# Accumulators that signal each column half, and a VectorE that adds the residual and takes the statistics half by half

**Trace summary.** One profiled execution on the slowest core, in us unless ns is written; L12 is line 12 of the kernel. 1 busy time (PEld: TensorE's weight loads), 2 busy tenths in 40 slices (PEclk: granted clock), 3 DMA queues, 4 the chain that ended last, 5 costly groups with the idle time before them and its releaser, 6 DMA issues.

```text
span 2758.1 us, 36937 instructions
## 1 busy us (share of the span) xinstructions
PE 2502.3 (91%) x14502; PEld 1711.1 (62%) x14502; DVE 1483.9 (54%) x2412; ACT 483.5 (18%) x918; POOL 120.5 (4%) x134
## 2 busy tenths in 40 slices
PE   7999999999999999997999789999998987877776
PEld 7997777999899588985766433333333763333233
DVE  6767554876876568766888723222225443112113
ACT  0003324100100231002221011111110532111111
POOL 1000000000000000003221100000000000000000
PEclk9999999999999998998999989999999998788888
DMA  7567643555556654564224579999997427999997
GB/s 251 188 221 270 236 135 102 180 184 195 170 184 212 251 177 166 183 257 128 61 61 160 221 303 422 422 422 422 422 422 303 174 81 327 422 422 422 422 422 308
DMA packets 234145, 712.29 MB, mean 258 GB/s; under 512 B 12645, under 2 KB 134517, under 8 KB 178624
## 3 DMA queue, kind: packets, MB, share of 16 engines
q1 hardware_dynamic: 223328, 676.37, 63.6%
q0 software_dynamic: 9856, 32.16, 3.3%
q10 hardware_dynamic: 864, 2.40, 0.2%
HBM read 708.69 MB, written 2.20 MB: 258 GB/s over the span
## 4 chain that ended last, share of the span: by engine, by line
PE 64%; DMA 23%; DVE 8%; issue 3%; ACT 1%; SPq 1%; POOL 0%; ACTq 0%; DVEq 0%; POOLq 0%
PE work L851 48%; PE acc L851 14%; DMA ring<-in_moe_down 12%; DMA ring<-in_moe_up 9%; PE work L867 2%; DMA ring<-in_ffn_w_in 1%; DMA ring<-in_ada_w 1%; SPq L711 1%; DVE stats L2286 0%; DVE scratch L2479 0%; DVE rows_h L2303 0%; DVE ring_parts L2146 0%; DVE scratch L2477 0%; DMA rows_x<-in_x 0%; DVE stats L2252 0%
## 5 line engine op out<-in xcount | busy, mean ns | idle before, releaser
L851 PE MATMUL work<-ring,scratch 128*64 128x512 f32 (+1 forms) x3008 | 560.2, 647 | 103.3 <-DMA ring<-in_moe_up 61.2
L851 PE MATMUL work<-rows_h_parts,ring_parts 128*128 128x256 f32 x3072 | 551.6, 286 | 18.2 <-DVE ring_parts L2139 8.4
L851 PEld LDWEIGHTS work<-rows_h_parts,ring_parts 128*128 128x128 f32 x3072 | 478.3, 195 | 22.7 <-issue 10.0
L851 PEld LDWEIGHTS work<-ring,scratch 128*64 128x64 f32 (+1 forms) x3008 | 146.6, 127 | 493.6 <-issue 283.8
L851 PE MATMUL work<-cols_x_parts,ring_parts 128*128 128x256 f32 x1536 | 415.3, 286 | 0.0
L2139 DVE TENSOR_TENSOR ring_parts<-ring,ring_parts 128x2048 fp32r<-128x2048 f32 x132 | 302.6, 2292 | 4.5
L851 PEld LDWEIGHTS work<-cols_x_parts,ring_parts 128*128 128x128 f32 x1536 | 288.1, 195 | 1.6
L851 PE MATMUL acc<-ring_parts,rows_h_parts 128*128 128x512 f32 x896 | 264.3, 391 | 0.0
L2688 DVE COPY scratch<-work 128x512 f32<-128x512 f32 x32 | 22.1, 691 | 368.8 <-PE work L851 368.8
L851 PE MATMUL work<-scratch 128*128 128x256 f32 (+4 forms) x1040 | 199.1, 379 | 6.4 <-issue 4.2
L851 PEld LDWEIGHTS acc<-ring_parts,rows_h_parts 128*128 128x128 f32 x896 | 165.1, 188 | 33.2 <-issue 1.0
(11 more groups left out here) (293 smaller groups left out, 2944.3 us busy)
## 6 DMA issues: line engine op xcount, KB each, us to landing
ring<-in_moe_down SPq DMA_DIRECT2D x128, 1024.0 KB, 25.9
ring<-in_moe_up SPq DMA_DIRECT2D x127, 1024.0 KB, 26.3
ring<-in_moe_gate SPq DMA_DIRECT2D x121, 1024.0 KB, 24.9
ring<-in_ffn_w_in SPq DMA_DIRECT2D x88, 1024.0 KB, 6.2
ring<-in_ada_w SPq DMA_DIRECT2D x48, 1024.0 KB, 9.5
ring<-in_ffn_w_out SPq DMA_DIRECT2D x44, 1024.0 KB, 6.0
ring<-in_xa_wkv SPq DMA_DIRECT2D x16, 1024.0 KB, 6.6
ring<-in_da_w_qkv SPq DMA_DIRECT2D x12, 1024.0 KB, 7.0
```

The lines of the kernel that those rows point to most:

```text
L851: ins = nc.tensor.matmul(o, lhsT, rhs, start=start, stop=stop, **kw)
```

**Timings so far.**

| | before |
|---|---|
| time, median of 3 runs | 2759.11 us (2756.96 to 2761.08) |
| the profiled execution | 2759.9 us, its span 2758.1 us |
| TensorE matmul busy | 2502.3 us (91%) |
| VectorE busy | 1483.9 us (54%) |
| ScalarE busy | 483.5 us (18%) |
| TensorE's granted clock over the span | 0.954 |
| chain that ended last | PE 64%, DMA 23%, DVE 8%, issue 3% |

**Computes.**

```python
for i in range(DEPTH):                        # first block
    x = layer_norm(a * x + 0.5 * swiglu_ffn(x, ffn_w_in[i, 0], ffn_w_out[i, 0]), ln_g[i, 0], ln_b[i, 0])
    h = diff_attention(x, ...) if i == 0 else pool_mixer(x, ...)
    x = layer_norm(a * x + h, ln_g[i, 1], ln_b[i, 1])
    x = layer_norm(a * x + memory_cross_attention(x, mem, ...), ln_g[i, 2], ln_b[i, 2])
    x = layer_norm(a * x + 0.5 * swiglu_ffn(x, ffn_w_in[i, 1], ffn_w_out[i, 1]), ln_g[i, 3], ln_b[i, 3])
...
for layer in range(DEPTH):                    # second block: hyena, then sliding-window attention
    ...
    lat = lat + mod_l[2] * y_l                # y_l: the mixer's product
    h_l = rms_norm(lat, norm2_w[layer]) * (1.0 + mod_l[4]) + mod_l[3]
    lat = lat + mod_l[5] * expert_choice_ffn(h_l, ...)
    ...                                       # in layer 0 the same for the context stream
return rms_norm(lat, final_norm_w)
```

**Modification.** Every matmul that completes a column half now raises `acc_full`, so it counts four per stage, not two. In the last step of the feed-forward product the order of the matmuls is changed so that the first half of a tile gets all its sums before the second half. `layer_norm` waits for half 0, adds it, takes its statistics, and then does the same for half 1; `acc_read` is still raised once per tile, by the addition of half 1. `mix` multiplies and adds half by half, in instructions of 512 columns in place of 1024. The norm behind the pool mixer (`prepare`) waits for both halves as before.

```diff
@@ -918,7 +918,7 @@
                                 continue
                             fin = kk == KB - 1
                             mm(acc[:, 2 * j + cb, :], x(kk, j), w[:, k, :], kk == 0, fin,
-                               acc_full if fin and cb == 1 else None, done=int(last and k == 3))
+                               acc_full if fin else None, done=int(last and k == 3))
 
             def split_done(stage, k):
                 pe.wait_ge(split_ready, plan[stage].splits + k + 1)
@@ -1012,7 +1012,7 @@
                                     kk = 4 * half + k
                                     fin = bool(wp and kk == KB - 1)
                                     mm(acc[:, 2 * j + cb, :], xs[xp][:, kk, c], ws[wp][:, k, :],
-                                       kk == 0 and not wp and not xp, fin, acc_full if fin and cb == 1 else None,
+                                       kk == 0 and not wp and not xp, fin, acc_full if fin else None,
                                        done=2 * int(bool(wp and j == NT - 1 and k == 3)))
 
             def out_product(stage):
@@ -1050,17 +1050,16 @@
                         read_out(pe, first_tile + h, tmore)
                     split(3 * u + 4 if not last else 3 * FSTEPS - 1, smore)
                     high, low = parts(n, 2)
-                    order = [(h, j) for h in range(2) for j in range(NT)]
+                    order = [(h, j, half) for h in range(2) for j in range(NT) for half in range(2)]
                     if last:
-                        order = [(h, j) for j in range(NT) for h in range(2)]
-                    for h, j in order:
-                        for half in range(2):
-                            final = last and h == 1 and half == 1
-                            b, c = (2 * u + h) % 4, slice(half * 512, half * 512 + 512)
-                            mm_split(acc[:, 2 * j + half, :],
-                                     (gated_high[:, b, j * P:(j + 1) * P], gated_low[:, b, j * P:(j + 1) * P]),
-                                     (high[:, h, c], low[:, h, c]), u == 0 and h == 0, last and h == 1,
-                                     acc_full if final else None, done=2 * int(h == 1 and j == NT - 1 and half == 1))
+                        order = [(h, j, half) for j in range(NT) for half in range(2) for h in range(2)]
+                    for h, j, half in order:
+                        final = last and h == 1
+                        b, c = (2 * u + h) % 4, slice(half * 512, half * 512 + 512)
+                        mm_split(acc[:, 2 * j + half, :],
+                                 (gated_high[:, b, j * P:(j + 1) * P], gated_low[:, b, j * P:(j + 1) * P]),
+                                 (high[:, h, c], low[:, h, c]), u == 0 and h == 0, final,
+                                 acc_full if final else None, done=2 * int(h == 1 and j == NT - 1 and half == 1))
 
                 def run(events, tb, lb, it, tper, lper):
                     tmore = 0 if it is None else it * (tper // 4)
@@ -1611,10 +1610,10 @@
             for j in range(NT):
                 for g in range(4):
                     for a in range(2):
-                        fin = g == 3 and a == 1
+                        fin = g % 2 == 1 and a == 1
                         mm(acc[:, 2 * j + g // 2, (g % 2) * 256:(g % 2) * 256 + 256],
                            pooled[:, 2 * g + a, j * P:(j + 1) * P], w[:, 2 * g + a, :], a == 0, a == 1,
-                           acc_full if fin else None, done=int(fin and j == NT - 1))
+                           acc_full if fin else None, done=int(g == 3 and fin and j == NT - 1))
             memory_values(1, 1)
             ada(2)
             cross_attention(1)
@@ -2237,19 +2236,24 @@
 
                 at, use = plan[stage], plan[acc_stage].acc
                 for j in range(NT):
-                    dve.wait_ge(acc_full, NT * use + j + 1)
                     if prepare is not None:
+                        dve.wait_ge(acc_full, 2 * (NT * use + j + 1))
                         prepare(j)
-                    else:
-                        for h in range(2):
-                            x = rows_x[:, j, h * 512:(h + 1) * 512]
-                            ins = nc.vector.scalar_tensor_tensor(out=x, in0=x, scalar=x_scale, in1=acc[:, 2 * j + h, :],
-                                                                 op0=ALU.mult, op1=ALU.add)
-                        ins.then_inc(acc_read, 1)
-                        dve.wait_ge(acc_read, NT * use + j + 1)
                     x = rows_x[:, j, :]
                     for h in range(2):
-                        step(nc.vector.bn_stats(stats[:, j, h, :], rows_x[:, j, h * 512:(h + 1) * 512]))
+                        half = rows_x[:, j, h * 512:(h + 1) * 512]
+                        if prepare is None:
+
+                            dve.wait_ge(acc_full, 2 * (NT * use + j) + h + 1)
+                            ins = nc.vector.scalar_tensor_tensor(out=half, in0=half, scalar=x_scale, in1=acc[:, 2 * j + h, :],
+                                                                 op0=ALU.mult, op1=ALU.add)
+                            if h:
+                                ins.then_inc(acc_read, 1)
+                                dve.wait_ge(acc_read, NT * use + j + 1)
+                            else:
+                                step(ins)
+                                step.settle()
+                        step(nc.vector.bn_stats(stats[:, j, h, :], half))
                     step.settle()
                     step(nc.vector.bn_aggr(mean_var[:, j, :], stats[:, j, :, :]))
                     step.settle()
@@ -2598,12 +2602,18 @@
 
                 def mix(i, scale):
                     at, j = plan[name(i // NT)], i % NT
-                    dve.wait_ge(acc_full, NT * at.acc + j + 1)
                     step.settle()
-                    nc.vector.tensor_tensor(mix_tmp, acc[:, 2 * j:2 * j + 2, :].rearrange("p a c -> p (a c)"), scale,
-                                            ALU.mult).then_inc(acc_read, 1)
-                    dve.wait_ge(acc_read, NT * at.acc + j + 1)
-                    step(nc.vector.tensor_tensor(rows_x[:, i, :], rows_x[:, i, :], mix_tmp, ALU.add))
+                    for h in range(2):
+                        c = slice(h * 512, h * 512 + 512)
+                        dve.wait_ge(acc_full, 2 * (NT * at.acc + j) + h + 1)
+                        ins = nc.vector.tensor_tensor(mix_tmp[:, c], acc[:, 2 * j + h, :], scale[:, c], ALU.mult)
+                        if h:
+                            ins.then_inc(acc_read, 1)
+                            dve.wait_ge(acc_read, NT * at.acc + j + 1)
+                        else:
+                            step(ins)
+                            step.settle()
+                        step(nc.vector.tensor_tensor(rows_x[:, i, c], rows_x[:, i, c], mix_tmp[:, c], ALU.add))
                     step.settle()
 
                 return mix
```

**Estimate beforehand.** The prediction put TensorE's own work and DMA on the chain for 87% of the span, VectorE for 8%. Its terms, -2.3 + 0.2 - 1.1 - 0.4 = -3.6 us, gave 2755.6 us, range 2751.5 to 2759.5.

**Effect.** New time over old: 0.9973, so close to no change.

| | before | after |
|---|---|---|
| median of 10 runs each | 2760.2 us (2756.96 to 2764.09) | 2752.88 us (2748.84 to 2755.45) |
| ratio after / before | | 0.9973, 95% interval 0.9964 to 0.9983 |
| the profiled execution | 2759.9 us, span 2758.1 us | 2752.63 us, span 2750.8 us |
| TensorE matmul busy | 2502.3 us | 2492.2 us |
| VectorE busy | 1483.9 us | 1487.0 us |

The kernel became faster by 7.3 us, by the ratio by 4.7 to 9.9 us. The likeliest case of the forecast was 2755.6 us, a gain of 3.6 us.

The account below looks back on a forecast made before the run.

Parts of the forecast that it names:

- the likeliest class: For the whole kernel: a time within 0.2% of the time before, chance 0.67.
- Who waits for a norm: Two layer norms, behind the first and the fourth feed-forward, hold TensorE up; gain 1.1 us, twice, counted as -2.3 us.
- The other norms hide behind products: Behind the other norms TensorE has products to do, or VectorE comes late; the last cross attention's norm pays +0.2 us.
- The size of the two feed-forward norms: Behind first and fourth feed-forward: half 0 complete 1.4 us earlier, less drains of 0.1 us per tile, 1.1 us gained each.
- The mixes: Last tile's product and addition ahead of the first and second expert stages: half done earlier, -1.1 us at each.
- later release of the accumulator: Ahead of the first expert stage: release after three half instructions, near 2.0 us instead of 1.24 us, +0.7 us.
- The sum is ... -3.6 us: Over the whole kernel: -2.3 + 0.2 - 1.1 - 0.4 = -3.6 us, with the gain let through the DMA-bound expert stages.

**Why the prediction held its range and missed half of the gain.**

The forecast was 2755.6 us, a gain of 3.6 us, in a range of 2751.5 to 2759.5 us, with a chance of 0.67 for a change within 0.2% and 0.25 for faster. Measured were 2752.88 us and a gain of 7.3 us, or 0.27%: inside the range, but not in the likeliest class, and twice the forecast gain.

**The main cause.** Two things add up. The first is the one forecast: the change shortens VectorE's part of the chain by 3.4 us in the two traces. The rest comes from TensorE's clock: its 14502 matmuls took 2492.2 us after and 2502.3 us before, and TensorE was busy at the lower clock for 149.7 us after and 171.5 us before. (Not all of the 10.1 us count: 5.6 us lie in the second expert stage, which waits for its weights anyway, 307.70 us busy before and 302.05 us after in a stretch of 397 us both times.)

That a good part of the clock's gain hangs on one place was seen with other kernels. With the halves in one single norm, the one behind the fourth feed-forward, the kernel was 6.6 us faster than before (3.0 to 10.2 us), though TensorE's wait there shrank by 1.3 us only. With 2.3 us of waiting added at that place to the kernel before, the time did not rise (ratio 0.9996, 0.9984 to 1.0008), though the interval just reaches the 2.3 us. The rest of the change, without that norm, was 2.8 us faster (0 to 5.8 us). So at that place it counts not only how long TensorE waits but also when it starts again.

The traces offer a mechanism. In nine profiles, one of each kernel, a restart 4.9 us or more ahead of the clock's rise went with no fall of the clock in the hyena stage that follows (205.2 to 205.8 us), and one 3.1 to 4.3 us ahead of it with one to three falls to 1.2 GHz behind the stage's gaps of 2.9 us (206.0 to 209.6 us). The shift of the restart shows in them too: less the part handed on from the restart before it, the restart lies 1.7 to 2.0 us ahead with the wait of before, 3.0 to 3.2 us ahead with the wait shortened by 1.3 us, and 2.9 us ahead with the added delay. That these falls make the times of the other, unprofiled runs is inferred and not shown. For it: 13 of 29 runs of the kernel before took over 2763.5 us and none of the 12 with the added delay. Against it as the whole account: the profiled run with three falls was a short one (2757.91 us), three falls cost only 4.4 us, and the profiles of the kernel before and after have no fall there at all.

**Who waits for a norm: the places right, the row misread.** The prediction said that the norms behind the first and the fourth feed-forward hold TensorE up, and took for it a row of waits for the layer norm's last operation (9.8 us, 2 times). Looked at by window, both of those waits lie behind the last cross attention, where the change gains nothing; TensorE's waits behind the two feed-forwards stand under other operations, and shrank from 3.2 to 2.3 us and from 18.1 to 16.8 us. The chain in order of time had the right places, and the sum was built on it. The other norms hide behind products, as was said: TensorE passes the other feed-forward norms at the same distance from the product before them (702.21 us less 691.20 us after, 704.35 us less 693.36 us before, both 11.0 us).

**The size of the two feed-forward norms: right within 0.3 us.** Forecast -1.1 us each; -0.85 us behind the first and -1.3 us behind the fourth. (The forecast's sum counted the two as -2.3 us; two times 1.1 us is 2.2 us.)

**The mixes and the later release of the accumulator: right.** Forecast -1.1, -1.1 and +0.7 us; in the traces -1.1, -1.1 and +0.8 us. The mix in halves alone took 2760.03 us, 2.8 us under the kernel before (+0.6 to -6.1 us).

**The step that failed: "The sum is ... -3.6 us", with nothing else moving.** The prediction added up the waits and took TensorE's own stretches as fixed. That the time stayed inside the range is in part luck: the range named no term for the clock, and the clock brought about half of the gain. The stretches were not fixed: the same 94 matmuls of the first expert took 20.55 us at a granted clock of 0.85 before and 17.59 us at 1.00 after. The page before showed the clock's dips in its row by slices and a kernel whose three runs differed by 4 us, and the sum had no term for either. The Trainium skill (TensorE: Matmul & The Clock Gate, part "The HAM clock gate") says that the clock follows the engine's recent activity and that the watch on it runs freely and "doesn't reset when your kernel starts". The traces agree: in nine of them the restart behind the last cross attention lies anywhere from 2.8 to 6.0 us ahead of the clock's rise. By that rule a shift of a restart can change the time by more or less than its own length; with 2.25 us of delay added the time did not rise.

**What made the order matter.** With the old order of the matmuls half 0 is complete 0.7 us before half 1 and not 1.4 us, and the kernel was about 5 us slower than the whole change by the ratios, where the waits alone give 1.4 us; with nearly 4 us of uncertainty either way the excess is not shown. The new order without VectorE's halves gave nothing (ratio 0.9996, 0.9985 to 1.0008). Restart and clock would fit this pair too, since the old order makes that restart 0.6 us earlier and not 1.3 us; that was seen in one profile (two falls) and not tested by itself.

**What stays open.** How the clock's part is shared out, and whether the falls in the hyena stage are what the halves behind the fourth feed-forward take away. Of the ten runs of the kernel before that stand beside the ten after the change, one took over 2763.5 us, so the 7.3 us between those medians are not the hyena stage's falls alone. The two traces have other gains, 1.9 us behind the first feed-forward and 3.0 us at the first expert, and losses of 1.5 and 2.3 us elsewhere. The 1.9 us may belong to the halves behind the first feed-forward: the clock falls there in none of the three profiles that have them with the new order of the matmuls, and in five of the other six. But the sixth, with TensorE's signals and the new order alone, has no fall either. The first expert's 64 matmuls took 13.95 us in six of the nine profiles (among them two of kernels with none of VectorE's halves) and 16.9, 16.5 and 15.3 us in those of the kernel before, of the change without the one norm and of the change with the old order. That fits a shift of the restart as well as the chance of the run, and was not tested by itself. The halves in the layer norms without those in the mixes measured -9.4 us (-6.1 to -13 us), more than the whole change; the intervals overlap. And the kernel before itself moved: 2760.2, 2760.45 and 2762.7 us in the three sets of runs, so that only ratios within a set compare well.

**What to carry to other kernels.**

Overlapping the first half of a reduction with the second half's matmuls pays once per place where the engine really waits, here about 1.1 us at four of the nine places that the change touches, and costs about 0.1 to 0.2 us per tile everywhere else and an accumulator that is released 0.8 us later. Read a row of waits with the window it comes from before a sum rests on it. Where a stage has regular gaps of TensorE, the time of the restart ahead of it may be worth more than the wait itself: look at the clock row, compare the spread of the runs and not only their median, and try a small delay of the restart before believing that a shorter or longer wait explains a change of a few microseconds.

**What the runs showed of the hardware that was not expected.**

- Twelve added VectorE copies, 2.25 us on the chain ahead of TensorE's restart behind the fourth feed-forward, left the median at 2760.89 us with the kernel before at 2762.7 us; none of the 12 runs took over 2763.5 us, where 13 of 29 did before.
- Time at the lower clock behind one restart moves the next restart by about half of it: 6.0 us from restart to rise behind the last cross attention went with 4.9 us behind the fourth feed-forward, and 2.8 us with 3.1 us. From the last product to the second restart it was 40.8 us in the one profile and 40.7 us in the other.
- A gap of 2.9 us of TensorE is followed by a clock of 0.51 for 3.4 us in some chunks of a stage and by full clock in others of the same shape; it lengthens a chunk from 61.6 us to 63.3 us.
- Single elements can be slow on VectorE while GpSimd works. In the timeline of the kernel before, a 128x1 operation that takes 0.16 us elsewhere took 2.19 us, and another 2.08 us, while a pair of GpSimd operations ran for 4.65 us:

```profile
1255.61 4.65 POOL L3026 TENSOR_TENSOR ring_parts<-ring,rows_h_parts 128x1024 fp32r<-128x1024 f32 x2 [2.09 <-ACT rows_h_parts L2011]
```

```profile
1255.58 0.16 DVE L2166 TENSOR_TENSOR newton<-rstd 128x1 f32<-128x1 f32 x1
1255.78 2.19 DVE L2168 TENSOR_TENSOR newton<-newton,spread 128x1 f32<-128x1 f32 x1
1258.00 0.15 DVE L2170 TENSOR_SCALAR newton<-newton 128x1 f32<-128x1 f32 x1
1258.19 2.08 DVE L2172 TENSOR_TENSOR rstd<-rstd,newton 128x1 f32<-128x1 f32 x1
```

The Trainium skill (SBUF — State Buffer, section "SBUF: two separate sides") says that a VectorE operation with two inputs in SBUF and a GpSimd operation that reads SBUF take turns on shared ports, each for its whole length. The trace agrees: both stretched operations have two inputs in SBUF, each took about as long as one of the two GpSimd operations (4.65 / 2 = 2.3 us), and the one-input operation between them took 0.15 us. The two stretched operations, 4.3 us together, lie on the chain to the very restart that matters here, before and after the change.
